# A two-layer trunk and a second block on one core: later VectorE steps and two banks instead of four in the merge stage

### What is the reference?

```
z  = (rmsnorm(x) * (1 + scale) + shift) @ w_in          # 13 kinds of columns
y_mla  = softmax attention (8 heads) * silu(gate)
y_pool = pooled windows @ pool_w * silu(gate)
y_gla  = rmsnorm(gated linear attention, forward + backward) * g * silu(gate)   # 4 heads, chunks
gates  = sigmoid(z_merge)                               # 3 x 1024 columns
merged = g_mla * (y_mla @ w_bm) + g_pool * (y_pool @ w_bp) + g_gla * (y_gla @ w_bg)
x = x + gate * rmsnorm(merged @ w_out)
```

### What does the change do?

For TensorE the four sums at f = 26 use banks 6, 7, 6, 7 instead of 6, 7, 4, 5. For ScalarE the table load stands behind the copy of `hi_upto(26)` instead of ahead of it, and `upper_branch(2)` is done behind `hi_upto` of f = 30 instead of ahead of that of f = 29. For VectorE, in the attention steps the first split of a step stands ahead of `normed_probabilities`, and `gated_pair(3)` behind the last split; in the merge stage `decayed` stands behind the split of its f, `states` is done at f = 6u+5 behind the split, `normed_output` behind the splits of f = 28 (was: ahead of that of f = 27) and `lower_branch(2)` behind that of f = 31 (was: ahead of that of f = 29).

```diff
@@ PE, output_sums
-                        bank = take((6, 7, 4, 5)[h], "N", l, h)
+                        bank = take(6 + h % 2, "N", l, h)
@@ ACT, merge loop
-                    if f == 26:
-                        tables(LN_EXP)
-                    if f == 29:
-                        upper_branch(2)
                     hi_upto(k + lead + more(l, f))
...
                     if f == 26:
+                        tables(LN_EXP)
                         for h in range(GH):
...
-                        for h in range(GH):
+                        for h in (2, 3):
                             taken_out("N", l, h)
                         A(EX[:, :, 0:w], EX[:, :, 0:w], ACT.Exp, scale=-0.5).then_inc(og_rstd, 1)
                         tables(EXP_TANH)
+                    if f == 30:
+                        upper_branch(2)
@@ DVE, attention steps
+                    if items:
+                        lo_upto(ahead(AT[items[0][0], l, items[0][1]], lead))
                     if u + 2 <= last_u:
                         normed_probabilities(u + 2)
-                    if items:
-                        lo_upto(ahead(AT[items[0][0], l, items[0][1]], lead))
...
-                    if u == last_u:
-                        gated_pair(3)
                     if items:
                         lo_upto(ahead(AT[items[-1][0], l, items[-1][1]], lead + (items[-1][0] == "gv")))
...
+                gated_pair(3)
@@ DVE, merge loop
-                    if f % 6 == 1 and f < 24:
-                        decayed(f // 6)
-                    if f == 27:
-                        normed_output()
-                    if f == 29:
-                        lower_branch(2)
                     lo_upto(k0 + f + lead + more(l, f))
...
+                    if f % 6 == 1 and f < 24:
+                        decayed(f // 6)
                     if f % 6 == 4 and f < 24:
                         masked(f // 6)
+                    if f % 6 == 5 and f < 24:
                         states(f // 6)
                     if f == 14:
                         lower_branch(1)
+                    if f == 28:
+                        normed_output()
+                    if f == 31:
+                        lower_branch(2)
```

### What does the profiler show before the change?

One profiled execution on the slowest core, in us unless ns is written; L12 is line 12 of the kernel. 1 busy time (PEld: TensorE's weight loads), 2 busy tenths in 40 slices (PEclk: granted clock), 3 DMA queues, 4 the chain that ended last, 5 costly groups with the idle time before them and its releaser, 6 DMA issues.

```text
span 1520.7 us, 23749 instructions
## 1 busy us (share of the span) xinstructions
PE 1436.2 (94%) x9888; PEld 1241.9 (82%) x9888; DVE 901.3 (59%) x1497; ACT 719.3 (47%) x1152; POOL 91.9 (6%) x125
## 2 busy tenths in 40 slices
PE   4999999899999997999999999989999999799997
PEld 2666666787887874787899999878999989799997
DVE  4454764244454526587377758766666568867642
ACT  4433333432324434544464655765445468644442
POOL 0100000000000011000000020001222000112200
PEclk8999999899999999999999999999999999999999
DMA  8323433122223352232254566424666625356661
GB/s 340 128 99 122 139 111 125 56 81 72 84 83 98 97 208 73 84 111 84 72 171 147 182 203 203 130 83 161 191 195 217 235 83 180 125 191 194 195 186 54
DMA packets 58841, 212.56 MB, mean 140 GB/s; under 512 B 6448, under 2 KB 7728, under 8 KB 58736
## 3 DMA queue, kind: packets, MB, share of 16 engines
q1 hardware_dynamic: 57408, 205.29, 41.1%
q0 software_dynamic: 1328, 5.77, 1.1%
HBM read 209.98 MB, written 1.05 MB: 139 GB/s over the span
## 4 chain that ended last, share of the span: by engine, by line
PE 86%; DVE 8%; ACT 3%; issue 1%; DMA 1%; SPq 0%; ACTq 0%; DVEq 0%
PE B L658 56%; PE B L676 8%; PE B L1090 7%; PE B L802 3%; PE B L1073 1%; DVE WL L1885 1%; PE B L882 1%; PE B L1101 1%; PE B L869 1%; PE B L688 1%; PE B L737 1%; DMA RAW<-wstream 1%; PE B L996 1%; ACT WH L1287 1%; PE B L1063 1%
## 5 line engine op out<-in xcount | busy, mean ns | idle before, releaser
L1885 DVE TENSOR_TENSOR WL<-RAW,WH 128x1024 fp32r<-128x1024 f32 x336 | 410.7, 1231 | 311.4 <-ACT WH L1287 311.0
L658 PE MATMUL B<-XH,WH 128*128 128x256 f32 (+1 forms) x1600 | 507.2, 317 | 3.7 <-DVE ZG L2031 2.4
L658 PE MATMUL B<-XH,WL 128*128 128x256 f32 (+1 forms) x1600 | 491.6, 307 | 0.0
L658 PE MATMUL B<-XL,WH 128*128 128x256 f32 (+1 forms) x1600 | 491.4, 307 | 0.0
L1287 ACT ACTIVATE WH<-RAW 128x1024 fp32r<-128x1024 f32 x336 | 346.5, 1053 | 105.5 <-DMA RAW<-wstream 105.1
L658 PEld LDWEIGHTS B<-XH,WH 128*128 128x128 f32 x1600 | 301.5, 188 | 32.8 <-issue 8.1
L658 PEld LDWEIGHTS B<-XL,WH 128*128 128x128 f32 x1600 | 301.5, 188 | 22.8 <-issue 6.0
L658 PEld LDWEIGHTS B<-XH,WL 128*128 128x128 f32 x1600 | 301.4, 188 | 17.8
L676 PE MATMUL B<-XH,WH 128*128 128x256 f32 (+1 forms) x208 | 72.6, 349 | 25.5 <-DVE XL L2329 13.5
L1090 PE MATMUL B<-HH,WH 128*128 128x256 f32 x304 | 84.3, 277 | 0.0
L1090 PE MATMUL B<-HH,WL 128*128 128x256 f32 x304 | 84.3, 277 | 0.0
(11 more groups left out here) (327 smaller groups left out, 2414.0 us busy)
## 6 DMA issues: line engine op xcount, KB each, us to landing
RAW<-wstream SPq DMA_DIRECT2D x384, 512.0 KB, 3.6
X<-x_t SPq DMA_DIRECT2D x4, 512.0 KB, 6.2
SW<-small POOLq DMA_DIRECT2D x2, 896.0 KB, 7.5
SW<-small POOLq DMA_DIRECT2D x2, 768.0 KB, 6.6
BT<-rel POOLq DMA_DIRECT2D x1, 1024.0 KB, 15.0
X<-consts POOLq DMA_DIRECT2D x1, 768.0 KB, 8.4
out_t<-X SPq DMA_DIRECT2D x3, 256.0 KB, 2.4
BT<-rel POOLq DMA_DIRECT2D x1, 512.0 KB, 10.7
```

The costliest lines, as they stand in the source:

```text
L658: last = mm(out, w, x, start=i == 0, stop=i == len(pairs) - 1)
L1885: v.tensor_tensor(lo_of(h), raw_of(h), hi_of(h).bitcast(f32), ALU.subtract).then_inc(lo_ready, 1)
```

### How long did it take before?

| what | value |
|---|---|
| median of 3 runs (lowest to highest) | 1522.55 us (1519.56 to 1523.94) |
| the profiled execution's own time | 1522.55 us |
| its span in the trace | 1520.7 us |
| PE busy, share of the span | 1436.2 us, 94% |
| weight loads of PE busy | 1241.9 us, 82% |
| DVE busy | 901.3 us, 59% |
| ACT busy | 719.3 us, 47% |
| mean granted clock of TensorE | 0.981 |

### What was predicted before the run?

TensorE, in program order, was taken as the bound. New waits of 2.3 + 3.1 + 2.0 + 6.8 + 1.75 + 4.2 = 20.15 us on 1522.55 gave 1542.7 us; own range 1538 to 1546.5, whole range 1533 to 1550.

### Did it help?

Change in run time: +1.8%.

The changed kernel takes 1549.61 us (median of 4 runs, 1547.92 to 1550.09) against 1521.94 us (1519.56 to 1523.94) of the kernel before, measured beside it: a ratio of 1.018 with a 95% interval of 1.0163 to 1.0198, 27.7 us more. The forecast was 1542.7 us, 20.15 us more. So the measured time lies outside the forecast's own range (1538 to 1546.5) and 0.4 us inside the range of the whole (1533 to 1550). The profiled execution took 1553.25 us, with a span of 1551.4 us and a mean granted clock of 0.974; the four timed runs have 0.977 or 0.978, the kernel before 0.981.

The account below looks back on a forecast made before the run.

Parts of the forecast that it names:

- what bounds the kernel: Whole kernel: TensorE is the bound and runs in program order, so each new wait of it adds to the time.
- The sums: Four sums at f = 26 in two banks: the third waits for the first logarithm, 2.3 us layer 0, 3.1 layer 1.
- `ZG` with the `KD` that it covers: `gated_pair(3)` behind the last split: first gate block 2.3 us later, 0.3 regained at `KD`; 2.0 us, layer 1 only.
- `YL`: Last branch's operands made later: the reader of `YL` in layer 1's merge stage waits, 1.75 us.
- In layer 0 the same moves cost nothing: Merge stage of layer 0: the 5.6 us column block hides the moves; `YL` fits to about 0.1 us.
- `decayed` and `states` 6.8 us: Layer 1's merge stage: later `KD` and `ST` make their readers wait over four units, 6.8 us; lower end 3.75.
- Both are not simply added: Layer 1's merge stage: of the lateness of `ST` and of the next unit's `KD`, the later counts.
- the attention steps, 4.2 us: Splits ahead of probabilities, layer 1: lateness grows over four steps from 666 to 701 us; 4.2 us, bounds 1.4 and 5.
- rival B: New waits in layer 1 take the clock down: three more dips, 5.1 us, 1547.8 us; chance 0.13.
- A: The engines' lead hides most: sums, bank of `ZG` and half the rest stay, 13.8 us, 1536.4; chance 0.17.
- C: At the sums, a drain behind the table load delays the logarithm, twice 1.4 us: 1545.5 us; chance 0.03.
- D: Attention steps: splits in front fill VectorE's wait for the exponentials, so not slower, 1520 us; chance 0.03.

Follow-up runs that it names:

- another bank: Changed kernel with the ring moved on by one ahead of the second half of branch blocks f = 11 and 23: 1543.66 us, ratio 1.0145.
- filled sums: Changed kernel with the wait between the second and third sum of squares filled by matmuls nobody reads, both layers: 1548.13 us, 1.0177.
- splits in front alone: Kernel before with only the first split moved ahead of the probabilities in the attention steps: 1523.48 us, 1.0017.
- states alone: Kernel before with only VectorE's `states` moved to f = 6u+5 behind the split: 1534.47 us, 1.0085.
- `decayed` back: Changed kernel with `decayed` put back ahead of the split, `states` left late: 1550.61 us, 1.0188.
- `decayed` alone: Kernel before with only VectorE's `decayed` moved behind the split of its f: 1530.95 us, 1.0061.
- states back: Changed kernel with `states` put back at f = 6u+4, `decayed` left late: 1541.07 us, 1.0132.
- six kernels with one part each: Kernel before with one part alone: sums 1.0059, `states` 1.0085, splits 1.0017, last branch's operands 1.0025, `decayed` 1.0061, last `gated_pair` 1.002.

### Why was the prediction right or wrong?

**Right: what bounds the kernel.** TensorE is in order, and the time is longer by its new waits; VectorE's and ScalarE's busy times are nearly the same in both kernels (898.2 for 901.3 us, 720.2 for 719.3). The kernel is slower, well beyond 0.3%.

**Right in mechanism and near in size.** The sums cost 1.9 and 3.0 us of waiting (forecast 2.3 and 3.1), `ZG` with the `KD` that it covers 1.84 (2.0), `YL` 1.9 (1.75). Rows:

```profile
775.46 0.42 DVE L2095 SCALAR_TENSOR_TENSOR ZG<-B,ZG 128x256 f32<-128x256 f32 x1
...
775.93 0.39 PE L658 MATMUL B<-XH,WH 128*128 128x256 f32 x1 [2.69 <-DVE ZG L2095]
...
903.97 1.42 DVE L2159 TENSOR_TENSOR YL<-ZG,YH 128x256 fp32r<-128x256 f32 x4
...
905.49 0.36 PE L658 MATMUL B<-YH,WH 128*128 128x256 f32 x1 [1.91 <-issue]
```

They answer and the earlier trace rows; "issue" stands where the profile has no event for `y_ready`, but the row of `YL` ends just ahead of the matmul.

**Wrong: "In layer 0 the same moves cost nothing".** The step asked who reads `ST`, and the first readers of `ST` do have cover in layer 0. It did not ask who takes the bank that `ST` frees. That cost 2.6 us in layer 0 and, in layer 1, 1.63 and 2.2 us where the step had 0.45 and 1.0. The run with another bank showed it: without the ring's clash layer 0's merge stage has no wait but that of the sums, and layer 1 has 5.2 us at `ST` and `KD`. So the term "`decayed` and `states` 6.8 us" holds 7.2 us in layer 1, by a wrong route: 5.2 by the chains that the step followed, and 2.0 by the bank. With layer 0 it is 9.8.

**Right: "Both are not simply added".** Alone, states wait 8.4 us and `decayed` 6.3; together 9.8.

**Too large: the attention steps, 4.2 us.** Measured are 1.1 us of waits and 2.2 us of time alone. Of four steps over which the lateness was to grow, two had VectorE at work without a pause, where the order costs nothing. A second thing hides in the sizes: a wait behind a slow clock is shorter. In the changed kernel the stretch from 696 to 708 us has a PEclk of 0.86 and 0.8 us of waiting for `ZG`; in the kernel with filled sums the same stretch is at 1.00 and waits 2.37 us. At full clock the new waits of the attention steps are thus 2.6 us (2.25 for `PR`, 2.37 for `ZG`, 0.4 for `Z`, less the 2.38 of before) and not 1.1:

```profile
696.00:708.00 12.00, 8.98 (x53) 6.51 (x51) 8.14 (x22) 4.97 (x10) 0.00 (x0) 0.86 0.26 85
```

```profile
695.00:707.00 12.00, 7.38 (x54) 5.46 (x52) 8.14 (x22) 4.97 (x10) 0.00 (x0) 1.00 0.26 83
```

**Missed in the forecast, held as rival B: the clock.** The sum priced a wait at its own length and the clock at nothing. B named the mechanism, three more dips and 1547.8 us, at a chance of 0.13. The measured time, 1549.61, is nearer to that than to the forecast; B is what happened, on top of the forecast's waits and with some seven more dips in the profiled execution (11.4 us by 1.7). The sums of layer 0 show the link plainly (0.83 with the wait idle, 1.00 with it filled), and layer 1's merge stage has 0.93 idle and 1.00 filled. The rule that the prediction took from the Trainium skill (TensorE: Matmul & The Clock Gate, Part 1), that the clock drops after idle time, agrees with the rows at the sums. The dip that the prediction named with it is another matter. B reads the earlier trace rows as a dip behind "small matmuls and waits", but TensorE has no wait there. From 700 to 732 us of the kernel before the clock is 1.00, behind a wait of 2.38 us, and it falls near 734 us after small matmuls without a pause.

**Rivals A, C and D.** A (the lead hides half) fell: 19.5 us of waits and not 13.8. C fell by the row at 882.83. D fell: splits in front alone are slower, 1.0008 at the least.

**The sum.** 20.15 forecast and 19.5 us of waits agree only because terms missed in both directions: 3 us too few for `decayed` and `states`, 3 us too many for the attention steps. That agreement is luck, and so is that the time still lies in the range of the whole, 0.4 us from its end. Of the 27.7 us, 19.5 are waits and about 7 the clock; some 1 to 2 us are not placed, where the clock of a run is known to 0.001 and thus to 1.5 us.

**The signs.** The prediction named what would show it. The waits at the sums (1.9 and 3.0 us), for `YL` (1.9) and for `ZG` at the first gate block (2.7) are there, and the clock did not fall below 0.97. Waits for `ST` in layer 1 alone did not come true, nor did a layer 0 of the old length up to 470 us (2.6 us of waits for the bank), nor some 6 us at the column near 701 with the `PR` before it (3.0).

**What stays open.** Which wait costs a dip and which doesn't. Length does not settle it. The wait of 1.9 us at the sums of layer 0 had a dip behind it in five traces of five. That of 1.9 us for `ST` at f = 23 of the same stage had none in the four traces that hold it idle (changed, states alone, `decayed` back, filled sums), nor had the 2.4 us for `KD` in layer 1 (`decayed` alone, states back). The dip near 700 us went when other waits, 200 us earlier, were filled; and a kernel with 1.35 us less to wait had more dips. Not every dip belongs to the wait just ahead of it.

### What carries over to other kernels?

When a step that frees a buffer of a ring is moved, count the takes from the ring behind it: the next taker of its bank waits for it, even if it reads nothing of what the step makes, and in this case the layer with the longer blocks had such waits too. Follow each moved step to all of its signals, the one that frees as well as the one that gives. And do not price a new wait of TensorE at its length alone: on the average of this case it cost 1.4 to 1.6 times that (27.7 by 19.5, 39.5 by 24.5), though a single wait can cost its length or a dip of 1.7 us on top.

### What did the runs show of the hardware?

The price of idle time on TensorE: in six kernels with one part each, 24.5 us of new waits took 39.5 us. Behind one wait of 1.9 us the granted clock over 20 us was 0.91 in all five kernels that left it idle, and 1.00 in the two that filled it. With ten waits filled by useless matmuls the merge stage of layer 1 ran in 136.0 us at a granted clock of 1.00, and in 143.3 us at 0.93 with the same waits left idle. Useless work in a wait was faster than no work there; over the whole kernel the medians differ by 2.4 us, within the intervals. The same stage of another kernel here, with 10.0 us idle, ran at 0.99.
